# A gated delta rule inside a two-layer kernel: decay factors applied to the keys by GpSimd ahead of the recurrence instead of on the results of its matmuls

### Which function is being tuned?

```python
def _chunk_gated_delta_rule(q, k, v, g, beta):
    ...
    gc = jnp.cumsum(g, axis=-1)
    ...
    t_mat = lax.linalg.triangular_solve(eye + a_mat, ..., left_side=True, lower=True)
    w_c = jnp.einsum("bnhcs,bnhsd->bnhcd", t_mat, beta[..., None] * k * jnp.exp(gc)[..., None])
    u_c = jnp.einsum("bnhcs,bnhse->bnhce", t_mat, beta[..., None] * v)
    qk = jnp.einsum("bnhcd,bnhsd->bnhcs", q, k) * decay
    q_dec = q * jnp.exp(gc)[..., None]
    g_last = gc[..., -1]
    k_dec = k * jnp.exp(g_last[..., None] - gc)[..., None]

    def step(state, xs):
        q_c, k_c, u, w, qk_c, gl = xs
        v_new = u - jnp.einsum("bhcd,bhde->bhce", w, state)
        o = jnp.einsum("bhcd,bhde->bhce", q_c, state) + jnp.einsum("bhcs,bhse->bhce", qk_c, v_new)
        state = state * jnp.exp(gl)[..., None, None] + jnp.einsum("bhcd,bhce->bhde", k_c, v_new)
        return state, o
```

### Which lines change?

Before, the decay factors enter behind the matmuls: `cr` multiplies the product by exp(gc) head by head, `crk` writes a second, scaled copy of the result, and `cs` multiplies the state by its decay while it adds. After, GpSimd multiplies the keys by the factors ahead of the chain (`kd` and `kE`, in `sc` beside `qd`), and a new GpSimd step `csc` multiplies the state by its decay once `co` has read it; `crk` is gone, and `cr` and `cs` are one plain subtraction and one plain addition over all four heads. The keys-times-state product now waits for `sc`, and `ckd` for `cn`. Some buffers change places, and some transfers and copies that reuse them wait for another step.

```diff
         self.xin = at(108, [128, 8, S])
         self.sqr1, self.acc1, self.rb1 = many(140, 2, 3, half), many(146, 2, 2, half), many(196.5, 2, 2, half)
-        self.qF, self.kF = at(108, [128, 4, S]), at(124, [128, 4, S])
+        self.kF, self.qF = at(108, [128, 4, S]), at(124, [128, 4, S])
         self.kT, self.vT = at(140, [128, 8, 512]), at(156, [128, 8, 512])
         self.kaF, self.vaT = at(172, [128, S]), at(176, [128, 8, 128])
...
         self.gu, self.gw = at(205, [128, 8, 8]), at(205.25, [128, 8, 8])
         self.small = at(205.5, [128, 9, 64])
-        self.G = {n: self.small[:, i, :].rearrange("p (n j) -> p n j", j=8) for i, n in enumerate(("g", "beta", "ngc", "kds", "egl", "nkds", "eg"))}
+        self.G = {n: self.small[:, i, :].rearrange("p (n j) -> p n j", j=8) for i, n in enumerate(("g", "beta", "ngc", "kds", "egl"))}
         self.hb, self.oh, self.bv = at(11.5, [33, 8]), at(172, [33, 512]), at(174, [8, 512])
 
...
         self.U = []
         for kb in (12, 48):
-            u = {n: many(kb + 2 * i, 16, 2, [128, 4, 128]) for i, n in enumerate(("EB", "D", "AT", "TT", "QK", "rk", "qd"))}
+            u = {n: many(kb + 2 * i, 16, 2, [128, 4, 128]) for i, n in enumerate(("EB", "D", "AT", "TT", "QK", "kd", "qd", "kE"))}
             u["T"], u["P"] = u["D"], u["EB"]
             u["S"], u["r"] = at(kb + 32, [128, 4, 128]), at(kb + 34, [128, 4, 128])
...
 
     def cR(d, i):
-        c = chunk(d, i)
-        q.wait_ge(done("cs", d, i - 1), *[done("kn", 0, h, f) for h in range(4) for f in range(2)])
-        heads(chain_bank("cR", d, i), lambda j: M.kF[:, j, c], lambda j: M.U[d]["S"][:, j, :]).then_inc(*tick("cR", d, i))
+        q.wait_ge(done("sc", d, i), done("cs", d, i - 1))
+        heads(chain_bank("cR", d, i), lambda j: buf(d, i, "kE")[:, j, :], lambda j: M.U[d]["S"][:, j, :]).then_inc(*tick("cR", d, i))
 
     def cT(d, i):
...
 
     def ckd(d, i):
-        n = i if d == 0 else 7 - i
-        q.wait_ge(done("crk", d, i), *[done("ktc", h, g) for h in range(4) for g in range(2)])
-        heads(chain_bank("ckd", d, i), lambda j: M.kT[:, n, 128 * j:128 * j + 128], lambda j: buf(d, i, "rk")[:, j, :]).then_inc(*tick("ckd", d, i))
+        q.wait_ge(done("cn", d, i), done("sc", d, i))
+        heads(chain_bank("ckd", d, i), lambda j: buf(d, i, "kd")[:, j, :], lambda j: M.U[d]["r"][:, j, :]).then_inc(*tick("ckd", d, i))
 
     def gs(d, i):
...
         q.wait_ge(done("gcum"), done("gd"))
         e.activation(M.small[:, 4, :], banks[3][:, 128:192], ACT.Exp)
-        e.activation(M.small[:, 6, :], M.small[:, 2, :], ACT.Exp, scale=-1.0)
         e.activation(M.small[:, 3, :], M.small[:, 3, :], ACT.Exp).then_inc(*tick("ge"))
-        q.wait_ge(part("ge", (), 1))
-        copy(M.small[:, 5, :], M.small[:, 3, :], scale=-1.0).then_inc(*tick("ge"))
 
     def gf():
...
             q.wait_ge(*[done(*x) for x in K.p1_x])
         else:
-            q.wait_ge(done("co", d, i - 1))
-        copy(M.U[d]["r"][:, :, :], v4(K.chain_bank("cT", d, i)), scale=-1.0 if i else 1.0).then_inc(*tick("cn", d, i))
-
-    def crk(d, i):
-        n, ps = i if d == 0 else 7 - i, K.chain_bank("cT", d, i)
-        q.wait_ge(done("cT", d, i), done("ge"))
-        if i == 0:
-            q.wait_ge(*[done(*x) for x in K.p1_x])
-        if i >= 2:
-            q.wait_ge(done("ckd", d, i - 2))
-        for j in range(4):
-            a = copy(M.unit(d, i, "rk")[:, j, :], ps[:, 128 * j:128 * j + 128], scale=G["nkds" if i else "kds"][:, n, 4 * d + j:4 * d + j + 1])
-        a.then_inc(*tick("crk", d, i))
+            q.wait_ge(done("co", d, i - 1), done("ckd", d, i - 1))
+        copy(M.U[d]["r"][:, :, :], v4(K.chain_bank("cT", d, i))).then_inc(*tick("cn", d, i))
 
     def gsq(d, i):
...
 
     def cr(d, i):
-        n, ps = i if d == 0 else 7 - i, K.chain_bank("cR", d, i)
-        q.wait_ge(done("cR", d, i), done("vsilu"), done("ge"), done("co", d, i - 1))
-        for j in range(4):
-            c = slice(128 * j, 128 * j + 128)
-            last = stt(M.U[d]["r"][:, j, :], ps[:, c], G["eg"][:, n, 4 * d + j:4 * d + j + 1], M.vT[:, n, c], ALU.mult, ALU.subtract)
-        last.then_inc(*tick("cr", d, i))
+        n = i if d == 0 else 7 - i
+        q.wait_ge(done("cR", d, i), done("vsilu"), done("co", d, i - 1), done("ckd", d, i - 1))
+        tt(M.U[d]["r"][:, :, :], M.vT[:, n, :].rearrange("p (j e) -> p j e", j=4), v4(K.chain_bank("cR", d, i)), ALU.subtract).then_inc(*tick("cr", d, i))
 
     def cO(d, i):
...
 
     def cs(d, i):
-        n, Sx, ps = i if d == 0 else 7 - i, M.U[d]["S"][:, :, :], v4(K.chain_bank("ckd", d, i))
+        Sx, ps = M.U[d]["S"][:, :, :], v4(K.chain_bank("ckd", d, i))
         q.wait_ge(done("ckd", d, i))
         if i:
-            q.wait_ge(done("co", d, i), done("ge"))
-            for j in range(4):
-                last = stt(Sx[:, j, :], Sx[:, j, :], G["egl"][:, n, 4 * d + j:4 * d + j + 1], ps[:, j, :], ALU.mult, ALU.add)
+            q.wait_ge(done("csc", d, i))
+            tt(Sx, Sx, ps, ALU.add).then_inc(*tick("cs", d, i))
         else:
             q.wait_ge(*[done(*x) for x in K.p1_x])
-            last = e.tensor_copy(Sx, ps)
-        last.then_inc(*tick("cs", d, i))
+            e.tensor_copy(Sx, ps).then_inc(*tick("cs", d, i))
 
     def gn(d, i):
...
             q.wait_ge(done("lb", 1, 0, TOP))
         if n == 7:
-            q.wait_ge(done("ckd", 0, 6), done("ckd", 1, 6))
+            q.wait_ge(done("sc", 0, 7), done("sc", 1, 7))
         out = M.yA[:, :, 384:512] if n == 7 else M.ao[:, :, :]
         e.tensor_copy(out, v4(banks[7])).then_inc(*tick("ao", n))
...
 def gpsimd_engine(e, q, K):
     M, B, p = K.mem, K.bulk, K.plan
-    done, part, tick = p.done, p.part, p.tick
+    done, part, tick, G = p.done, p.part, p.tick, M.G
 
     def low(out, x, high):
         return e.tensor_tensor(out, x, high.bitcast(F32), ALU.subtract)
+
+    def over(t):
+        return t.unsqueeze(2).broadcast_to([128, 4, 128])
 
     def wlo(n):
...
     def sc(d, i):
         n = i if d == 0 else 7 - i
-        c = slice(128 * n, 128 * n + 128)
+        c, u = slice(128 * n, 128 * n + 128), {k: M.unit(d, i, k)[:, :, :] for k in ("kd", "qd", "kE", "EB")}
         if i >= 2:
-            q.wait_ge(done("co", d, i - 2))
+            q.wait_ge(done("co", d, i - 2), done("ckd", d, i - 2))
         else:
             q.wait_ge(*[done(*x) for x in K.p1_x])
-        q.wait_ge(part("ebx", (d, i), 1), *[done("kn", 1, h, f) for h in range(4) for f in range(2)])
-        e.tensor_tensor(M.unit(d, i, "qd")[:, :, :], M.qF[:, :, c], M.unit(d, i, "EB")[:, :, :], ALU.mult).then_inc(*tick("sc", d, i))
+        q.wait_ge(done("ge"), done("gd"), *[done("ktc", h, g) for h in range(4) for g in range(2)])
+        q.wait_ge(part("ebx", (d, i), 1))
+        e.tensor_tensor(u["kd"], M.kT[:, n, :].rearrange("p (j d) -> p j d", j=4), over(G["kds"][:, n, 4 * d:4 * d + 4]), ALU.mult)
+        q.wait_ge(*[done("kn", g, h, f) for g in range(2) for h in range(4) for f in range(2)])
+        e.tensor_tensor(u["qd"], M.qF[:, :, c], u["EB"], ALU.mult)
+        e.tensor_tensor(u["kE"], M.kF[:, :, c], u["EB"], ALU.mult).then_inc(*tick("sc", d, i))
+
+    def csc(d, i):
+        n, Sx = i if d == 0 else 7 - i, M.U[d]["S"][:, :, :]
+        q.wait_ge(done("co", d, i), done("cs", d, i - 1))
+        e.tensor_tensor(Sx, Sx, over(G["egl"][:, n, 4 * d:4 * d + 4]), ALU.mult).then_inc(*tick("csc", d, i))
 
     def ap(g, n):
...
 
     def ya(h, j):
-        q.wait_ge(done("aout", 6 if h else 3), done("ckd", 0, 6), done("ckd", 1, 6))
+        q.wait_ge(done("aout", 6 if h else 3), done("sc", 0, 7), done("sc", 1, 7))
         if h == 0:
             q.wait_ge(done("yah", 1, j), done("yal", 1, j))
...
 
     def zl(h, j):
-        q.wait_ge(done("z_out", j), done("ckd", 0, 6), done("ckd", 1, 6))
+        q.wait_ge(done("z_out", j), done("sc", 0, 7), done("sc", 1, 7))
         if h == 0:
             q.wait_ge(done("zh", 1, j), done("zlo", 1, j))
...
 
     def hx(g, h):
-        q.wait_ge(*[done("sc" if g < 2 else "cR", d, 7) for d in range(2)])
+        q.wait_ge(*[done(x, d, 7) for x in ("qkm", "sc") for d in range(2)])
         start(M.H[:, 2 * g:2 * g + 2, HALF[h]], A["xT"][:, 2 * g:2 * g + 2, HALF[h]], "hx", g, h)
 
...
                 add("pe", "cR", d, i, rank=2, ring="chain", frees=[("cr", (d, i))], behind=[("co", (d, i - 1))])
                 add("dve", "cr", d, i, rank=2)
-            add("pe", "cT", d, i, rank=2, ring="chain", frees=[("cn", (d, i))] + ([("crk", (d, i))] if i < 7 else []))
+            add("pe", "cT", d, i, rank=2, ring="chain", frees=[("cn", (d, i))])
             add("act", "cn", d, i, rank=2)
             add("pe", "co", d, i, rank=2, ring="chain", frees=[("cO", (d, i))], behind=[("co", (1 - d, 7 - i))] if i >= 4 else ())
             add("dve", "cO", d, i, rank=2)
             if i < 7:
-                add("act", "crk", d, i, rank=2)
+                if i:
+                    add("pool", "csc", d, i, rank=2)
```

(10 more changed lines are left out.)

### What did one profiled run look like?

How to read it: one execution, slowest core, us unless ns; L and a number is a source line. 1 busy time by engine, 2 the same in 40 slices (tenths; PEclk the granted TensorE clock), 3 DMA queues, 4 the chain that set the end, 5 groups by cost and what they waited for, 6 DMA issues and landing times.

```text
span 2330.7 us, 31242 instructions
## 1 busy us (share of the span) xinstructions
PE 2264.6 (97%) x11379; PEld 1783.8 (77%) x11379; DVE 1590.2 (68%) x2216; ACT 1115.1 (48%) x2008; POOL 1034.2 (44%) x643
## 2 busy tenths in 40 slices
PE   8999989988989999999999999999999999999999
PEld 6778867666868888887887767667678788888886
DVE  7765757767497555589539788877978665545745
ACT  5654246675255555544446455555523332225653
POOL 2212235434147666656866211111123675546763
PEclk9999989999999999999999999999999999999999
DMA  4113454325224444855452301111123433338654
GB/s 157 46 39 96 146 151 112 95 83 190 92 80 176 168 154 148 282 180 175 149 171 78 122 28 55 41 42 46 37 90 119 140 122 109 117 126 296 193 167 149
DMA packets 156068, 289.43 MB, mean 124 GB/s; under 512 B 34915, under 2 KB 47459, under 8 KB 155916
## 3 DMA queue, kind: packets, MB, share of 16 engines
q1 hardware_dynamic: 155916, 287.44, 37.6%
HBM read 207.88 MB, written 79.51 MB: 123 GB/s over the span
## 4 chain that ended last, share of the span: by engine, by line
PE 83%; DVE 8%; DMA 3%; issue 3%; ACT 2%; POOL 1%; SPq 0%; DVEq 0%; POOLq 0%; ACTq 0%
PE bank L619 12%; PE bank L623 12%; PE bank L621 12%; PE bank L844 11%; PE bank L842 11%; PE bank L840 11%; PE bank L689 2%; PE bank L931 2%; PE bank L905 2%; PE bank L918 2%; ACT t L973 1%; DVE t L1395 1%; PE bank L827 1%; PE bank L817 1%; PE bank L809 1%
## 5 line engine op out<-in xcount | busy, mean ns | idle before, releaser
L2060 POOL TENSOR_TENSOR t<-t,t 128x512 fp32r<-128x512 f32 (+1 forms) x494 | 813.4, 1657 | 1090.4 <-ACT t L973 1076.4
L973 ACT ACTIVATE t<-t 128x512 fp32r<-128x512 f32 (+1 forms) x689 | 449.0, 676 | 673.9 <-PE bank L844 271.0
L619 PE MATMUL bank<-t,t 128*128 128x512 f32 x1360 | 551.0, 405 | 8.4 <-ACT t L973 8.2
L623 PE MATMUL bank<-t,t 128*128 128x512 f32 x1360 | 532.1, 391 | 1.8 <-DVE t L1395 1.3
L621 PE MATMUL bank<-t,t 128*128 128x512 f32 x1360 | 531.4, 391 | 0.3 <-POOL t L2060 0.2
L840 PE MATMUL bank<-t,t 128*128 128x512 f32 x1316 | 513.9, 391 | 9.9 <-DVE t L1780 8.3
L842 PE MATMUL bank<-t,t 128*128 128x512 f32 x1316 | 513.4, 390 | 1.8 <-POOL t L2060 1.8
L844 PE MATMUL bank<-t,t 128*128 128x512 f32 x1316 | 513.3, 390 | 1.5 <-DVE t L1395 1.5
L619 PEld LDWEIGHTS bank<-t,t 128*128 128x128 f32 x1360 | 256.3, 188 | 74.0 <-issue 22.6
L623 PEld LDWEIGHTS bank<-t,t 128*128 128x128 f32 x1360 | 255.9, 188 | 58.7 <-DVE t L1395 2.2
L621 PEld LDWEIGHTS bank<-t,t 128*128 128x128 f32 x1360 | 256.5, 189 | 54.9 <-issue 4.8
(11 more groups left out here) (247 smaller groups left out, 2673.4 us busy)
## 6 DMA issues: line engine op xcount, KB each, us to landing
t<-in_w SPq DMA_DIRECT2D x87, 512.0 KB, 3.6
hid_scr<-t SPq DMA_DIRECT2D x112, 256.0 KB, 2.2
t<-hid_scr SPq DMA_DIRECT2D x112, 256.0 KB, 2.7
t<-in_wf SPq DMA_DIRECT2D x80, 256.0 KB, 3.2
t<-in_wf SPq DMA_DIRECT2D x36, 512.0 KB, 4.0
g_scr<-t SPq DMA_DIRECT2D x36, 512.0 KB, 2.9
t<-g_scr SPq DMA_DIRECT2D x72, 256.0 KB, 3.7
t<-in_wo SPq DMA_DIRECT2D x24, 512.0 KB, 3.7
```

The source lines that it names most:

```text
L619: e.matmul(ps[:, :], hi[:, w, :], XH[:, x, hs], start=k == 0, stop=False)
L623: last = e.matmul(ps[:, :], hi[:, w, :], XL[:, x, hs], start=False, stop=k == j.nk - 1)
L973: return e.activation(out, in_, ACT.Copy, **kw)
L2060: return e.tensor_tensor(out, x, high.bitcast(F32), ALU.subtract)
```

### How long did it take before?

| | before |
|---|---|
| median of 3 runs | 2333.04 us (2333.03 to 2336.53) |
| profiled execution | 2333.04 us, span 2330.7 us |
| busy: TensorE (PE) | 2264.6 us, 97% |
| busy: VectorE (DVE) | 1590.2 us, 68% |
| busy: ScalarE (ACT) | 1115.1 us, 48% |
| busy: GpSimd (POOL) | 1034.2 us, 44% |

### What was predicted before the run?

TensorE was taken to bound the 300 to 550 us stretch, with 29.2 us idle. Saved and added waits nearly cancel, attention's new order adds a few us either way: about 3 us more, 2336 us, range 2324 to 2352.

### What happened to the run time?

Run time went up by 0.66%.

The changed kernel takes 2348.55 us (median; 2346.58 to 2351.05), the kernel before 2333.03 us beside it. The ratio is 1.0066, 95% interval 1.0052 to 1.0080: 15.5 us slower. So the versions are compared by their ratios first.

The account below looks back on a forecast made before the run.

Parts of the forecast that it names:

- the central sum: Whole kernel: saved and added waits nearly cancel, leaving about 3 us more, 2336 us.
- saved and added waits: Delta-rule chain, 300 to 550 us: at most 27 us saved; 41 us latency, partly hidden, and perhaps 8 us added.
- either way: Interleaved attention: a new order of its steps adds a few us, as gain or loss.
- what bounds the stretch: 300 to 550 us: TensorE is the bound, busy 220.8 of 250 us, so at most 29.2 us can be won.
- what is moved: Chain: ScalarE loses about 15.8 us, VectorE some 11 us; GpSimd (POOL) gains 44 multiplications, 57 us.
- the savings as a counterweight: Along the chain: some 2 us saved a step, 14 steps, at most 27 us were nothing else in the way.
- the stretching of VectorE: VectorE operations on two SBUF tiles: more GpSimd (POOL) work stretches more of them, perhaps 8 us back.
- The rival: Chain's 2 us a step bind, GpSimd (POOL) has slack enough, a third of idle time goes: 2323 us; no chance stated.

### Why the prediction had the direction and missed the size

The forecast was 2336 us (2324 to 2352), slightly slower; the kernel took 2348.55 us, 15.5 us slower than before (ratio 1.0066, 1.0052 to 1.0080). The range held the time; the central sum, 3 us, was a fifth of the loss. That the sign came out is in part luck: the 3 us were what remained of saved and added waits, beside a term "either way" of the same size.

**The main cause.** TensorE stood idle longer in a stretch where it is the bound: in the profiled executions 11.6 of the 16.3 us by which the span grew are idle time, and 10.8 us of idle time were added by the end of that stretch. The largest share goes with the order of the steps, as far as the runs separate it. The new GpSimd work lies in the preparation of the chunks, and the program's planner puts every engine's steps into one fixed list around its length; the lists that come out keep TensorE waiting longer. The kernel before, told only to plan for three multiplications in place of one, with unchanged instructions, was 0.71% slower (0.45% to 0.97%), with 9.7 us more idle time. The changed kernel with its lists kept and the 32 key multiplications taken out was still 0.58% slower (0.39% to 0.77%), and with short fills in their place 0.41% (0.25% to 0.57%); 6.2 and 7.2 of the 10.8 us of idle time stayed. So the multiplications themselves account for some 4 us of the waits, and the rest stays with the lists and with the state's decay, which these two versions keep on GpSimd and which, put there alone, added 2.1 us of idle time to the kernel before. Planned anew without the multiplications, and with the state's decay back on VectorE, the kernel was level with the one before (ratio 0.9994, 0.9979 to 1.0009; 42.0 us of idle time in both). But the new lists are no mere accident that the old ones would mend: the changed work in the old lists was 1.09% slower. The planning won back 0.43 of those 1.09%; the loss of 0.66% is what was left.

**What the clock adds.** The forecast had no term for TensorE's clock. The changed kernel's 18 executions had a mean granted clock of 0.986 of full speed, 24 of the kernel before 0.992. At equal clocks (0.986 to 0.988) the medians are 2347.3 us (11 executions) and 2337.0 us (8 of the kernel before, from all the comparisons): some 10 us apart, as much as the added idle time. By this estimate the part of the loss beyond those 10 us is TensorE's own work at a lower clock. The versions with more idle time tend to have lower clocks, but no run shows that the one brings the other.

**Which part of the work.** Planned for each part by itself, the state's decay on GpSimd cost 0.17% (0.02% to 0.32%) and the key multiplications with everything else 0.33% (0.19% to 0.47%); their sum, 0.50%, agrees with 0.66% within the intervals. Each figure holds for one list.

**Right: what bounds the stretch and what is moved.** TensorE's instructions stayed the same and no wait of TensorE names GpSimd. ScalarE was relieved of 15.7 us (15.8 forecast), VectorE's two groups, the residual and the state's update, of 11.3 us (11 forecast), and GpSimd's busy time rose by 57.9 us (57 forecast).

**Wrong: the savings as a counterweight.** The forecast set some 2 us for each of 14 steps of the chain against the added waits. The version without the GpSimd work and with most of the savings (no scaled copies, one subtraction for the residual; the state's update as before), planned anew, ran at 0.9994 of the kernel before: no measurable gain, and not one microsecond of TensorE's idle time less. The shorter chain did not end the waits that hold TensorE; attention's product waits for VectorE, which the change more than doubled from 4.1 to 9.9 us, are one kind of these.

**Wrong in size: the stretching of VectorE.** The forecast took 8 us for the slower operations on two SBUF tiles; five groups of them grew by 17.8 us, more than the 11.3 us that VectorE was relieved of. The 32 multiplications alone account for about the 8 us: with the lists kept and the multiplications taken out the groups were 8.3 us shorter, with fills 9.0 us. In the kernel before, the state's decay alone on GpSimd stretched the same groups by 6.9 us, and the order planned for a longer step by 2.2 us. With the same lists the two largest groups had means of 1.26 and 1.34 us beside the multiplications and 1.05 and 1.15 us beside fills, while operations that read a PSUM bank stayed at 0.68 us. The Trainium skill (SBUF — State Buffer, section "Who interferes with whom") says that a VectorE instruction with two SBUF inputs contends with a GpSimd instruction that reads SBUF, and not with one that only writes it. The trace agrees: beside neither multiplications nor fills the means were 1.07 and 1.12 us, much as beside the fills. For the time this term weighs less than its size: with the multiplications gone and the lists kept VectorE's groups were 8.3 us quicker and TensorE's idle time 4.6 us shorter.

**Wrong in size: the order.** The forecast let a new order of the interleaved attention add "a few us either way". Another order of the same instructions cost 0.71%, about 17 us (0.0071 of 2333 us), the largest term of all.

**The rival, a faster kernel at 2323 us,** needed GpSimd to have slack and the chain to bind. GpSimd's share of the stretch rose from 109 to 159 of 250 us, and shortening the chain gained nothing that could be measured.

**What stays open.** Which displaced steps carry the loss was not isolated; nor how much of a planned order's 0.2 to 0.7% follows from the longer GpSimd step and how much is the chance of one list against another. A list that happens to be bad could also hide what the savings are worth. For that, several lists for each amount of work would have to be run.

### What carries over to other kernels?

Where a planner fixes each engine's list, a change of one step's length acts through every list: the versions here, each with a list made for it, lay between 0.9994 and 1.0071 of the kernel before, and crossing work and lists cost 1.1%. So an experiment that takes work out must be run both with the lists kept and planned anew, and the two answer different questions. Time alone can mislead there: in the trace of the changed kernel with its key multiplications taken out and its lists kept, TensorE's waits were 4.6 us shorter, and yet the stretch ended 2.1 us later, with TensorE busy for longer at a lower clock. Split the time of the bounding engine into idle and busy before a cause is read from it. Here, work moved to an engine with idle time was not free, and a saving that ended no wait of the bound brought nothing.

### What did the runs show of the hardware?

GpSimd's 128x512 float32 multiplication took 1.12 us on average with one operand broadcast along the row (`kd`), and 1.38 and 1.50 us with two full operands (`qd`, `kE`); a fill of the same tile took 0.53 us. VectorE's 128x512 operations on two SBUF tiles ran from 0.68 us for a single plain add to group means of 1.34 us in the changed kernel, while those with a PSUM operand kept 0.68 us in the same stretch. TensorE's clock fell to 0.50 within 4 us in which it was busy for 0.09 us, and stayed there through 8 us of full work; executions of one kernel with mean clocks of 0.995 and 0.986 differed by 11 to 12 us.
